# Key/value statistics of a hybrid encoder layer: GpSimd halves each group of squares before TensorE sums it

## The chip, the cores and the metric

The kernel runs on the 8 cores of one Trainium2 chip. Each core has TensorE (PE in the rows), VectorE (DVE), ScalarE (ACT), GpSimd (POOL) and SyncE (SP), which issues DMAs; GpSimd issues DMAs too. The metric is the device time in microseconds of the slowest core, from the first to the last instruction with what lies around them. All cores run the same program: each owns 1024 of the 8192 tokens, but computes keys and values of all 8192 for itself, so there is no exchange between cores.

## The reference

The reference is one layer of an encoder: RMS norm, one input projection, three branches (self-attention, gMLP, attention to memory tokens), gates, an output projection, and a squared-ReLU MLP. What matters here is the norm ahead of keys and values:

```python
def rms_norm(x, g):
    xf = x.astype(jnp.float32)
    y = xf * lax.rsqrt(jnp.mean(xf * xf, axis=-1, keepdims=True) + EPS)
    return (y * g.astype(jnp.float32)).astype(x.dtype)

h = rms_norm(x, norm_mix[l])          # x: (1, 8192, 2048)
proj = h @ w_in[l]
q, k, v, zg, qm, gate_logits = jnp.split(proj, SPLIT_IDX, axis=-1)
q = apply_axial_rope(rms_norm(q.reshape(B, S, N_Q_HEADS, HEAD_DIM), q_norm[l]), cos, sin)
k = apply_axial_rope(rms_norm(k.reshape(B, S, N_KV_HEADS, HEAD_DIM), k_norm[l]), cos, sin)
```

## The kernel before

The tokens are taken in 16 groups T of 512, each in two halves H = 2T and 2T + 1 of 256 tokens. A half of x stands transposed in one of four buffers `xs`, as 128 partitions x 16 channel blocks x 256 tokens in bf16. GpSimd loads it from f32 with a cast (`x_load`, L1911 in the rows): a load is issued when the half that was in its buffer has been multiplied and squared.

Keys and values of a group are four blocks `kv_mm(T, sub)` on TensorE, each of 16 matmuls with 512 columns (L360), one for each channel block and 128 tokens. The projection is of x without its norm; the factor of each token, 1/sqrt(mean of squares + eps), is applied when ScalarE copies the result out of PSUM (`kv_evac`, which needs `rtok`).

The mean of squares comes in four pieces j to a group: piece j is half j // 2, channel blocks 0 to 7 or 8 to 15. ScalarE squares pieces 0, 1 and 3 (128 x 2048 elements, L948), VectorE piece 2 (`square2`, L1212), into one of the two buffers `sqs[j % 2]`. TensorE then sums over channels in `stat_burst(T, j)`: for each of the two 128-token parts, eight matmuls with the squares as the weights and a column of ones, so that a piece is a burst of 16 matmuls of one column (L385). A square may overwrite its buffer when the burst of two pieces before is done. When the four bursts of a group are done, `stat_root` on ScalarE and `stat_recip` on VectorE give the factor.

The order on every engine is written out by hand. TensorE runs each burst between two blocks, one block behind:

```python
            if T > 0:
                kv_mm(T, 0)
                stat_burst(T, 2)
                kv_mm(T, 1)
                stat_burst(T, 3)
                kv_mm(T, 2)
            if nxt:
                stat_burst(T + 1, 0)
            if T > 0:
                kv_mm(T, 3)
            if nxt:
                stat_burst(T + 1, 1)
```

After them come the transposes of the keys of the group before (`k_tr`, L363, 8 matmuls). Group 0 is different: its blocks run while x and the weights arrive, and its four bursts and the first two of group 1 come one after another, ahead of `kv_mm(1, 0)`. VectorE's other work in the stage is the norm and the rotation of the keys (`k_rope_a`, `k_rope_b`: 12 operations with two inputs in SBUF a group, L1212), two sums (L1249), a copy (L1295), and the scaling of the q weights (L1313). SyncE loads the rotary tables and the q weights meanwhile.

Of the kernel before, what the change touches and what calls it, by code (L numbers as in the profile page):

```python
# [10 lines left out]
ALU = mybir.AluOpType  # L11
# [9 lines left out]
NT = 16  # L21
# [27 lines left out]
def build():  # L49
# [36 lines left out]
    def B(off_kb, shape, dt):  # L86

        if off_kb >= 108:
            off_kb += 0.5
        isz = 4 if dt == F32 else 2  # L90
        n = int(np.prod(shape))
        off = int(off_kb * 1024)
        assert off % 4 == 0 and off + n * isz <= ARENA_KB * 1024
        a = arena[:, off // 2: off // 2 + n * isz // 2]
        if dt == F32:
            a = a.bitcast(F32)
        if len(shape) == 2:
            a = a.rearrange("p (a b) -> p a b", b=shape[1])
        elif len(shape) == 3:
            a = a.rearrange("p (a b c) -> p a b c", b=shape[1], c=shape[2])  # L100
        return a
# [9 lines left out]
    def sg(name):  # L111

        if name not in sems:
            sems[name] = st.enter_context(nc.semaphore(name))
        return sems[name]
# [41 lines left out]
    sqs = [B(32, [8, 256], BF16), B(36, [8, 256], BF16)]  # L157
# [128 lines left out]
    def pr_at(p, n):  # L286

        return 7 * (NGP + p) + n
# [25 lines left out]
    def ring_of(n):  # L314
        return ring[RING_AT[n % 3]]

    def ring_sem(n):
        return sg(f"d_ring{RING_AT[n % 3]}")
# [4 lines left out]
    def ring_src(n):  # L323
        if n < 16:
            return wp5_d[n]
        return wout_d[n - 16]

    def ffn_src(f):
        g8, i = divmod(f, 8)
        return wup_d[g8 * 4 + i] if i < 4 else wdn_d[g8 * 4 + i - 4]  # L330
# [19 lines left out]
    def x_sem(H):  # L350
        return sg(f"d_xs{H % 4}")
# [4 lines left out]
    def tensor_program(pe):  # L356
        w = Gate(pe)
# [15 lines left out]
            i.then_inc(sg("kv_mm"), 1)  # L373

        def stat_burst(T, j):
            if j == 2:
                w.wait_ge(sg("sq_dve"), T + 1)
            else:
                w.wait_ge(sg("sq_act"), 3 * T + (1, 2, 0, 3)[j])
            if j == 0:  # L380
                w.wait_ge(sg("rt_sd"), T - 1)
            for s2 in range(2):
                o = 512 * (T % 2) + 2 * (j // 2) + s2
                for k in range(8):
                    i = pe.matmul(psum[:, o:o + 1], lhsT=sqs[j % 2][:, k, 128 * s2:128 * s2 + 128], rhs=ones[:, 0:1],  # L385
                                  start=j == 0 and s2 == 0 and k == 0, stop=j % 2 == 1 and k == 7, skip_group_check=True)
            i.then_inc(sg("burst"), 1)

        def stat_row(T):
# [28 lines left out]
        for j in range(4):  # L418
            stat_burst(0, j)
        for T in range(NT):  # L420
            nxt = T + 1 < NT
# [6 lines that stand above are left out]
                if T >= NT - 2:  # L428
                    stat_row(T)
# [7 lines that stand above are left out]
                k_tr(T - 1)  # L437
# [1469 lines left out]
    def gpsimd_program(pool):  # L1907
        w = Gate(pool)

        def load(out, in_, sem):  # L1910
            pool.dma_start(out=out, in_=in_).then_inc(sem, 16)  # L1911

        def x_load(H):
            if H >= 4:
                T, half = divmod(H - 4, 2)
                w.wait_ge(sg("kv_mm"), 4 * T + 2 * half + 2)
                w.wait_ge(sg("sq_act"), 3 * T + 2 + half)
                if half == 1:
                    w.wait_ge(sg("sq_dve"), T + 1)
            load(xs[H % 4], xT_all[H], x_sem(H))  # L1920

        def nh_power(n):

            w.wait_ge(sg("nh_ss"), n + 1)
            w.wait_ge(sg("nh_out"), n)
            pool.tensor_scalar(out=m_ss, in0=m_ss, scalar1=128.0 * EPS, scalar2=None, op0=ALU.add).then_inc(sg("p_eps"), 1)
            w.wait_ge(sg("p_eps"), n + 2)
            pool.tensor_tensor(out=m_rs, in0=m_ss, in1=m_half, op=ALU.pow).then_inc(sg("nh_rs"), 1)  # L1928

        def v_power(lo, hi):  # L1930
            w.wait_ge(sg("v_ss"), hi)
            pool.tensor_scalar(out=vss[:, lo:hi], in0=vss[:, lo:hi], scalar1=512.0 * EPS, scalar2=None, op0=ALU.add).then_inc(sg("p_eps"), 1)
            w.wait_ge(sg("p_eps"), 11 + hi // 4)
            pool.tensor_tensor(out=vrs[:, lo:hi], in0=vss[:, lo:hi], in1=m_half, op=ALU.pow).then_inc(sg("v_rs"), 1)

        def ring_load(n):
            m = n - 3
            if n == 0:
                w.wait_ge(sg("zu_mm"), 8)
            elif n == 1:  # L1940
                w.wait_ge(sg("zv_mm"), 8)
            elif n == 2:
                w.wait_ge(sg("m_out"), 8)
            elif m < OUT0:
                if m < 2:
                    w.wait_ge(sg("br_mm"), 6 * (m + 1))
                elif m % 2 == 0:
                    w.wait_ge(sg("pr"), 7 * (3 * (m // 2 - 1) + 2))
                else:
                    w.wait_ge(sg("br_mm"), 12 * (m // 2 + 1))  # L1950
                if m == OUT0 - 1:
                    w.wait_ge(sg("d_xres10"), 16)
                if m == 0:
                    w.wait_ge(sg("mix"), 8)
            load(ring_of(n).rearrange("p (a b) c -> p a (b c)", b=4), ring_src(n), ring_sem(n))

        for q in range(4):
            for hh in range(2):
                load(xs[hh][:, 4 * q:4 * q + 4], xT_all[hh][:, 4 * q:4 * q + 4, :], sg(f"d_x{hh}{q}"))
        x_load(2)  # L1960
        x_load(3)
        load(ident, ident_d, sg("d_ident"))
        for H in range(4, 2 * NT):
            x_load(H)
        w.wait_ge(sg("q_mm"), 8)
        load(wqm, wqm_d, sg("d_wqm"))
        load(wzu, wzu_d, sg("d_wzu"))
        w.wait_ge(sg("q_rope"), 8)
        load(wsT, wsT_d, sg("d_wsT"))
        w.wait_ge(sg("scores"), (12 * 64 - 1) // GS + 1)  # L1970
        load(wmkv[:, 0:8], wmkv_d[:, 0:8, :], sg("d_wmkv"))
        w.wait_ge(sg("mem_ms"), 1)
        pool.tensor_scalar(out=mem_ms, in0=mem_ms, scalar1=EPS, scalar2=None, op0=ALU.add).then_inc(sg("p_eps"), 1)
        w.wait_ge(sg("p_eps"), 1)
        pool.tensor_tensor(out=mem_rs, in0=mem_ms, in1=m_half[:, 0:2], op=ALU.pow).then_inc(sg("mem_rs"), 1)
        w.wait_ge(sg("scores"), NG)
        load(wmkv[:, 8:16], wmkv_d[:, 8:16, :], sg("d_wmkv"))
        for n in range(8):
            nh_power(n)
        w.wait_ge(sg("p3_mm"), 8)  # L1980
        load(wzv, wzv_d, sg("d_wzv"))
        nh_power(8)
        nh_power(9)
        ring_load(0)
        v_power(0, 4)
        ring_load(1)
        v_power(4, 8)
        for n in range(2, OUT0):
            ring_load(n)
        for n in range(OUT0, NRING):  # L1990
            ring_load(n)
        w.wait_ge(sg("br_mm"), 96)
        load(wo4.rearrange("p (a b) c -> p a (b c)", b=4), wout_d[3], sg("d_wo4"))
        for f in range(32):
            m = f - 2
            if f == 0:
                w.wait_ge(sg("out_mm"), 20)
            elif f == 1:
                w.wait_ge(sg("out_mm"), 28)
            elif m == 0:  # L2000
                w.wait_ge(sg("up_mm"), 8)
            else:
                w.wait_ge(sg("pr"), pr_at(last_of_load[m], 7))
            load(fring[f % 2].rearrange("p (a b) c -> p a (b c)", b=4), ffn_src(f), sg(f"d_ffn{f % 2}"))
# [107 lines left out]
    @block.gpsimd  # L2112
    def _(e):
        gpsimd_program(e)
# [110 lines left out]
```

## Time and profile before

| what | value |
|---|---|
| median of 3 runs | 2256.57 us (2256.46 to 2319.62) |
| the profiled execution | 2255.45 us, span of its slowest core 2253.9 us |
| spans of the 8 cores | 2251.5 to 2253.9 us, granted clock 0.995 to 0.996 |
| TensorE busy | 2186.5 us, 97% of the span |
| VectorE, ScalarE, GpSimd busy | 52%, 43%, 3% |
| the matmuls of one column (L385) | 1024 recorded, 34.6 us |

The key/value stage is the first eighth of the span. In a row of the timeline the first number is the start in us, the second the time of the instruction or of the run of like instructions, and the brackets hold the idle time of that engine ahead of it with what ended it. Matmuls are pipelined, so that the time of a run of them reaches a little into the next. A few matmul records can be missing.

### The profile page before, as it was taken

Reading aid. Unit: us, or ns where it says so; the run is one execution under the profiler, and the core shown is the slowest. Engines: PE = TensorE matmul, PEld = TensorE weight load, DVE = VectorE, ACT = ScalarE, POOL = GpSimd, SP = SyncE. Lnnn points to the kernel's source line nnn. Section 1 sums busy time; section 2 is a strip of 40 time slices with the busy share of each in tenths; the row PEclk is TensorE's granted clock in tenths of the full one; section 3 lists DMA queues with packets and bytes.
Section 4 is the critical chain, followed back from the end, with each engine's and each line's share of the span. In section 5 each row is a group of like instructions: output and inputs, shape, how many; then the busy total and the mean of one; then the engine's idle time right before and its main releaser. Section 6 shows DMA issues by size and latency. Waiting matters only on the chain.

```text
span 2253.9 us, 37103 instructions; the slowest of 8 cores (2251.5 to 2253.9 us)
## 1 busy us (share of the span) xinstructions
PE 2186.5 (97%) x14158; PEld 1148.3 (51%) x14416; DVE 1163.3 (52%) x1982; ACT 966.5 (43%) x1177; POOL 68.5 (3%) x127
## 2 busy tenths in 40 slices
PE   4999998999999999999999999999999999999999
PEld 2555545777777764544444444444444444444444
DVE  2766675111111124456666662477755765766576
ACT  3666647999999961411111111234014203302410
POOL 1000000000000001000000000000000000000000
PEclk8999999999999999999999999999999999999999
DMA  9999806100002122554445548545874784576575
GB/s 192 186 195 194 159 1 115 30 29 30 30 29 57 39 38 38 87 101 75 75 75 93 93 90 211 115 110 99 185 147 85 154 191 83 115 178 136 98 163 164
DMA packets 33915, 241.52 MB, mean 107 GB/s; under 512 B 3664, under 2 KB 4048, under 8 KB 16464
## 3 DMA queue, kind: packets, MB, share of 16 engines
q0 software_dynamic: 13968, 153.26, 40.4%
q1 hardware_dynamic: 19776, 85.88, 11.5%
q8 instruction: 119, 1.95, 0.3%
q14 instruction: 52, 0.43, 0.1%
HBM read 368.27 MB, written 24.12 MB: 174 GB/s over the span
## 4 chain that ended last, share of the span: by engine, by line
PE 75%; ACT 18%; DMA 3%; issue 2%; DVE 1%; POOL 0%; DVEq 0%; ACTq 0%; POOLq 0%
PE psum L880 32%; PE psum L360 30%; ACT arena L948 18%; PE psum L745 11%; DMA arena<-xT_all 2%; DVE arena L1212 1%; DMA arena<-wdn 1%; PE psum L385 1%; PE psum L363 1%; PE psum L500 0%; POOL arena L1911 0%; POOL arena L1928 0%; DVE arena L1357 0%; DVE arena L1441 0%; DVE arena L1333 0%
## 5 line engine op out<-in xcount | busy, mean ns | idle before, releaser
L360 PE MATMUL psum<-arena 128*128 128x512 bf16 (+2 forms) x4154 | 958.8, 373 | 41.2 <-DMA arena<-xT_all 21.7
L948 ACT ACTIVATE arena<-psum 128x1536 bf16<-128x1536 f32 (+3 forms) x570 | 601.6, 1174 | 884.2 <-PE psum L880 473.4
L880 PE MATMUL psum<-arena 128*128 128x512 bf16 x3403 | 747.2, 379 | 5.2 <-DVE arena L1212 1.5
L1212 DVE TENSOR_TENSOR arena<-arena 128x1024 bf16<-128x1024 bf16 (+7 forms) x1071 | 624.8, 626 | 77.5 <-PE psum L360 18.9
L360 PEld LDWEIGHTS psum<-arena 128*128 128x128 bf16 (+1 forms) x4320 | 392.0, 98 | 430.6 <-issue 45.1
L880 PEld LDWEIGHTS psum<-arena 128*128 128x128 bf16 x3472 | 339.0, 98 | 413.2 <-issue 5.8
L1212 DVE TENSOR_TENSOR arena<-arena,psum 128x512 f32<-128x512 f32 x462 | 317.0, 686 | 393.5 <-PE psum L880 180.4
L948 ACT ACTIVATE arena<-arena 128x512 bf16<-128x512 f32 (+4 forms) x378 | 285.9, 766 | 285.2 <-DVE arena L1212 213.8
L500 PEld LDWEIGHTS psum<-arena 128*128 128x128 bf16 x4096 | 261.1, 97 | 82.5 <-issue 2.4
L500 PE MATMUL psum<-arena 128*128 128x129 bf16 x4096 | 289.9, 219 | 0.3 <-ACT arena L948 0.3
L745 PE MATMUL psum<-arena 128*128 128x512 bf16 x1153 | 259.8, 379 | 3.7 <-DVE arena L1212 2.5
L1384 DVE COPY arena<-psum 128x129 f32<-128x129 f32 x16 | 4.7, 293 | 373.8 <-PE psum L500 373.8
L745 PEld LDWEIGHTS psum<-arena 128*128 128x128 bf16 x1176 | 114.9, 98 | 142.0 <-issue 3.9
L948 ACT ACTIVATE arena<-psum,arena 128x256 bf16<-128x256 f32 (+4 forms) x214 | 77.3, 437 | 73.2 <-PE psum L360 45.7
L1212 DVE TENSOR_TENSOR arena<-psum,arena 128x512 f32<-128x512 f32 (+2 forms) x98 | 61.0, 635 | 73.9 <-PE psum L880 58.9
L385 PEld LDWEIGHTS psum<-arena 128*128 128x128 bf16 x1024 | 34.7, 96 | 19.7 <-issue 6.0
L385 PE MATMUL psum<-arena 128*128 128x1 bf16 x1024 | 34.6, 163 | 5.8 <-ACT arena L948 4.7
L363 PE MATMUL psum<-arena 128*128 128x128 bf16 x328 | 26.4, 221 | 7.7 <-DVE arena L1212 5.7
L1249 DVE TENSOR_REDUCE arena<-arena 128x4 f32<-128x512 f32 x32 | 21.8, 682 | 20.4 <-ACT arena L948 19.7
L1911 POOL DMA_DIRECT2D arena<-xT_all x38 | 20.8, 560 | 235.6 <-PE psum L360 179.4
L363 PEld LDWEIGHTS psum<-arena 128*128 128x128 bf16 x328 | 20.5, 98 | 13.6 <-issue 9.0
L1377 DVE SCALAR_TENSOR_TENSOR arena<-arena 128x512 bf16<-128x512 f32 x32 | 22.1, 746 | 7.6 <-DMA arena<-xT_own 7.6
(52 smaller groups left out, 209.9 us busy)
## 6 DMA issues: line engine op xcount, KB each, us to landing
arena<-wp POOLq DMA_DIRECT2D x16, 2048.0 KB, 15.7
arena<-wup POOLq DMA_DIRECT2D x16, 2048.0 KB, 15.9
arena<-wdn POOLq DMA_DIRECT2D x16, 2048.0 KB, 18.8
arena<-xT_all POOLq DMA_DIRECT2D x30, 1024.0 KB, 13.1
outT<-arena SPq DMA_DIRECT2D x14, 1024.0 KB, 9.5
arena<-outT SPq DMA_DIRECT2D x12, 1024.0 KB, 22.8
arena<-hsum_d SPq DMA_DIRECT2D x9, 1024.0 KB, 6.8
arena<-wq SPq DMA_DIRECT2D x16, 512.0 KB, 16.1
```

The costliest lines, as they stand in the source:

```text
L360: return pe.matmul(out, lhsT=lhsT, rhs=rhs, start=start, stop=stop)
L363: return pe.transpose(out=out, in_=in_, identity=ident)
L385: i = pe.matmul(psum[:, o:o + 1], lhsT=sqs[j % 2][:, k, 128 * s2:128 * s2 + 128], rhs=ones[:, 0:1], start=j == 0 and s2 == 0 and k == 0, s ...
L500: m = pe.matmul(psum[:, out_at(j):out_at(j) + 129], lhsT=pp[g % 4][:, i, j * 128:(j + 1) * 128], rhs=V[:, kt, 128 * hk:128 * hk + 129], st ...
L745: m = pe.matmul(bank(at), lhsT=a[:, k], rhs=b[:, k], start=first and k == 0, stop=k == 7, skip_group_check=True)
L880: m = pe.matmul(bank(at), lhsT=a[:, k], rhs=b[:, k], start=start and k == ks[0], stop=k == 7, skip_group_check=True)
L948: return act.activation(out=out, in_=in_, func=func, **kw)
L1212: return dve.tensor_tensor(out=out, in0=in0, in1=in1, op=op)
L1249: dve.reduce_sum(out=k_ss[:, 4 * i:4 * i + 4], in_=src, axis=AX.X).then_inc(sg("k_ss"), 1)
L1377: dve.scalar_tensor_tensor(out=hT[:, 2 * q + c, t * 512:(t + 1) * 512], in0=xo[q % 2][:, c], scalar=g_mix[2 * q + c], in1=r_bc[t], op0=ALU ...
L1384: dve.tensor_copy(out=o_raw[u % 2][:, 3], in_=psum[:, 512 * 7:512 * 7 + 129]).then_inc(sg("o_raw"), 1)
L1911: pool.dma_start(out=out, in_=in_).then_inc(sem, 16)
```

## The change

`sq_add` is new. After each piece is squared, GpSimd adds the upper four of its eight channel blocks onto the lower four, in place and in bf16, and `stat_burst` multiplies only the four that are left: 8 matmuls of one column instead of 16. The burst waits for the add and no longer for the square. GpSimd's order is written out anew, since the adds stand between the loads of x.

```diff
--- before.py
+++ after.py
@@ -373,17 +373,14 @@
             i.then_inc(sg("kv_mm"), 1)
 
         def stat_burst(T, j):
-            if j == 2:
-                w.wait_ge(sg("sq_dve"), T + 1)
-            else:
-                w.wait_ge(sg("sq_act"), 3 * T + (1, 2, 0, 3)[j])
+            w.wait_ge(sg("sq_sum"), 4 * T + j + 1)
             if j == 0:
                 w.wait_ge(sg("rt_sd"), T - 1)
             for s2 in range(2):
                 o = 512 * (T % 2) + 2 * (j // 2) + s2
-                for k in range(8):
+                for k in range(4):
                     i = pe.matmul(psum[:, o:o + 1], lhsT=sqs[j % 2][:, k, 128 * s2:128 * s2 + 128], rhs=ones[:, 0:1],
-                                  start=j == 0 and s2 == 0 and k == 0, stop=j % 2 == 1 and k == 7, skip_group_check=True)
+                                  start=j == 0 and s2 == 0 and k == 0, stop=j % 2 == 1 and k == 3, skip_group_check=True)
             i.then_inc(sg("burst"), 1)
 
         def stat_row(T):
@@ -1919,6 +1916,14 @@
                     w.wait_ge(sg("sq_dve"), T + 1)
             load(xs[H % 4], xT_all[H], x_sem(H))
 
+        def sq_add(T, j):
+            if j == 2:
+                w.wait_ge(sg("sq_dve"), T + 1)
+            else:
+                w.wait_ge(sg("sq_act"), 3 * T + (1, 2, 0, 3)[j])
+            lo, hi = sqs[j % 2][:, 0:4], sqs[j % 2][:, 4:8]
+            pool.tensor_tensor(out=lo, in0=lo, in1=hi, op=ALU.add).then_inc(sg("sq_sum"), 1)
+
         def nh_power(n):
 
             w.wait_ge(sg("nh_ss"), n + 1)
@@ -1960,8 +1965,21 @@
         x_load(2)
         x_load(3)
         load(ident, ident_d, sg("d_ident"))
-        for H in range(4, 2 * NT):
-            x_load(H)
+        for j in range(4):
+            sq_add(0, j)
+        for T in range(NT):
+            if T > 0:
+                sq_add(T, 3)
+            if T + 1 < NT:
+                sq_add(T + 1, 0)
+            if T + 2 < NT:
+                x_load(2 * T + 4)
+            if T + 1 < NT:
+                sq_add(T + 1, 1)
+            if T + 2 < NT:
+                x_load(2 * T + 5)
+            if T + 1 < NT:
+                sq_add(T + 1, 2)
         w.wait_ge(sg("q_mm"), 8)
         load(wqm, wqm_d, sg("d_wqm"))
         load(wzu, wzu_d, sg("d_wzu"))
```

GpSimd's queue after the first loads, before, where the loads of halves 4 to 7 stand; each waits for matmuls and squares of the half that it overwrites:

```order
L1911 DMA arena<-xT_all 128x1024 x8
L1911 DMA arena<-xT_all 128x4096 x2
L1911 DMA arena<-ident 128x128
L1911 DMA arena<-xT_all 128x4096 [waits kv_mm,sq_act]
L1911 DMA arena<-xT_all 128x4096 [waits kv_mm,sq_act,sq_dve]
L1911 DMA arena<-xT_all 128x4096 [waits kv_mm,sq_act]
L1911 DMA arena<-xT_all 128x4096 [waits kv_mm,sq_act,sq_dve]
```

The same place now (the lines of the file have moved by a few):

```order
L1908 DMA arena<-ident 128x128
L1925 TENSOR_TENSOR arena<-arena 128x1024 [waits sq_act] x2
L1925 TENSOR_TENSOR arena<-arena 128x1024 [waits sq_dve]
L1925 TENSOR_TENSOR arena<-arena 128x1024 [waits sq_act] x2
L1908 DMA arena<-xT_all 128x4096 [waits kv_mm]
L1925 TENSOR_TENSOR arena<-arena 128x1024 [waits sq_act]
L1908 DMA arena<-xT_all 128x4096 [waits kv_mm]
L1925 TENSOR_TENSOR arena<-arena 128x1024 [waits sq_dve]
L1925 TENSOR_TENSOR arena<-arena 128x1024 [waits sq_act] x2
L1908 DMA arena<-xT_all 128x4096 [waits kv_mm]
```

The load of half 4 now stands behind the four adds of group 0 and the first of group 1; each later first load of a pair stands behind the first add of the next group, which waits for that group's first square.

TensorE's queue in group 1, before, from its first block to the third:

```order
L360 MATMUL psum<-arena 128x512 [waits d_xs2,kv_out]
L360 MATMUL psum<-arena 128x512 x15
L385 MATMUL psum<-arena 128x1 [waits sq_dve]
L385 MATMUL psum<-arena 128x1 x15
L360 MATMUL psum<-arena 128x512 [waits kv_out]
L360 MATMUL psum<-arena 128x512 x15
L385 MATMUL psum<-arena 128x1 [waits sq_act]
L385 MATMUL psum<-arena 128x1 x15
```

The same place now:

```order
L360 MATMUL psum<-arena 128x512 [waits d_xs2,kv_out]
L360 MATMUL psum<-arena 128x512 x15
L382 MATMUL psum<-arena 128x1 [waits sq_sum]
L382 MATMUL psum<-arena 128x1 x7
L360 MATMUL psum<-arena 128x512 [waits kv_out]
L360 MATMUL psum<-arena 128x512 x15
L382 MATMUL psum<-arena 128x1 [waits sq_sum]
L382 MATMUL psum<-arena 128x1 x7
```

Nothing changed its place on TensorE; each burst lost half of its matmuls, and its wait is for GpSimd. ScalarE, VectorE and SyncE keep their instructions and their order.

## Rows read from the trace of the kernel before

**Rows 1.** 120 to 160 us: busy us by engine, clock, DMA

```profile
120.00:160.00 40.00, 39.66 (x336) 20.73 (x340) 27.20 (x50) 26.35 (x40) 2.64 (x5) 1.00 1.01 192
```

**Rows 2.** TensorE by form, 90 to 250 us (busy us, mean ns)

```profile
L385 PE MATMUL psum<-arena 128*128 128x1 bf16 x656 | 22.2, 163 | 0.0
```

**Rows 3.** timeline of one group (start us, us, engine, line, operation)

```profile
118.93 1.91 ACT L948 ACTIVATE arena<-arena 128x2048 bf16<-128x2048 bf16 x1 [1.63 <-DMA arena<-xT_all]
...
121.63 0.54 PE L385 MATMUL psum<-arena 128*128 128x1 bf16 x16
...
122.40 0.53 POOL L1911 DMA_DIRECT2D arena<-xT_all  x1 [7.57 <-PE psum L360]
...
125.48 0.54 PE L385 MATMUL psum<-arena 128*128 128x1 bf16 x16
...
125.89 3.61 PE L360 MATMUL psum<-arena 128*128 128x512 bf16 x16
...
127.91 1.22 DVE L1212 TENSOR_TENSOR arena<-arena 128x2048 bf16<-128x2048 bf16 x1 [0.61 <-DMA arena<-xT_all]
...
130.50 0.53 POOL L1911 DMA_DIRECT2D arena<-xT_all  x1 [7.58 <-PE psum L360]
...
133.64 0.54 PE L385 MATMUL psum<-arena 128*128 128x1 bf16 x16
...
137.49 0.54 PE L385 MATMUL psum<-arena 128*128 128x1 bf16 x16
```

**Rows 4.** who waited for whom, 60 to 280 us (us, times, longest)

```profile
ACT arena L948 <- DMA arena<-xT_all: 13.8, 8, 2.6
```

**Rows 5.** loads of x, 60 to 284 us

```profile
DMA to landing us min/median/max: 11.2/13.0/14.5
```

**Rows 6.** timeline at the end of the stage

```profile
270.02 1.22 DVE L1212 TENSOR_TENSOR arena<-arena 128x2048 bf16<-128x2048 bf16 x1
...
277.27 0.54 PE L385 MATMUL psum<-arena 128*128 128x1 bf16 x16
```

**Rows 7.** GpSimd's and VectorE's operations by form, whole span

```profile
L1928 POOL TENSOR_TENSOR arena<-arena 128x4 f32<-128x4 f32 x10 | 10.4, 1035 | 1.5
...
L1212 DVE TENSOR_TENSOR arena<-arena 128x1024 bf16<-128x1024 bf16 x415 | 267.3, 685 | 7.0 <-DMA arena<-wdn 6.7 <-DMA arena<-wup 0.3
...
L1212 DVE TENSOR_TENSOR arena<-arena 128x1024 f32<-128x1024 f32 x10 | 12.2, 1224 | 0.8
...
L1212 DVE TENSOR_TENSOR arena<-arena 128x2048 f32<-128x2048 f32 x2 | 4.6, 2284 | 0.0
```

**Rows 8.** timeline of groups 0 and 1

```profile
40.48 1.23 DVE L1212 TENSOR_TENSOR arena<-arena 128x2048 bf16<-128x2048 bf16 x1 [14.06 <-PE psum L385]
...
40.87 1.91 ACT L948 ACTIVATE arena<-arena 128x2048 bf16<-128x2048 bf16 x1 [3.15 <-PE psum L385]
...
44.38 3.71 ACT L948 ACTIVATE arena<-arena 128x2048 bf16<-128x2048 bf16 x2 [0.48 <-DMA arena<-xT_all]
...
48.24 0.57 PE L385 MATMUL psum<-arena 128*128 128x1 bf16 x16 [1.23 <-ACT arena L948]
...
49.34 5.16 PE L360 MATMUL psum<-arena 128*128 128x512 bf16 x15 [0.54 <-ACT arena L948]
```

**Rows 9.** VectorE's operations by form, 90 to 250 us

```profile
L1212 DVE TENSOR_TENSOR arena<-arena 128x512 f32<-128x512 f32 x61 | 39.5, 689 | 2.1
...
L1212 DVE TENSOR_TENSOR arena<-arena 128x256 f32<-128x256 f32 x41 | 14.7, 420 | 2.1 <-DVE arena L1212 2.1
...
L1212 DVE TENSOR_TENSOR arena<-arena 128x512 bf16<-128x512 f32 x20 | 12.9, 689 | 1.0
...
L1212 DVE TENSOR_TENSOR arena<-arena 128x2048 bf16<-128x2048 bf16 x10 | 12.2, 1223 | 6.7 <-DMA arena<-xT_all 6.7
```

**Rows 10.** timeline near 937 us, GpSimd beside VectorE

```profile
936.98 1.04 POOL L1934 TENSOR_TENSOR arena<-arena 128x4 f32<-128x4 f32 x1
937.56 0.69 DVE L1212 TENSOR_TENSOR arena<-arena 128x512 bf16<-128x512 f32 x1
```

## The prediction

> **What bounds the kernel now.** First the stretches: from 120 to 160 us, in the middle of the key/value stage (groups 1 to 15, 49 to 290 us), TensorE is busy 39.66 of 40 us at the full granted clock, and the 16 DMA engines have a share of 1.01 [rows 1]. The stage is therefore limited by TensorE, with the loads just keeping up. Then the groups of instructions: between 90 and 250 us the statistics matmuls cost 22.2 us for 656, 34 ns each [rows 2]. Then the timeline of one group, to see who is late for whom [rows 3]. A group takes from the burst at 121.63 to that at 137.49, 15.86 us. Each burst of 16 stands between two blocks of 16 wide matmuls and none waits: block and burst take 3.85 us (121.63 to 125.48). The square of piece 2 on VectorE ends at 129.13 and its burst starts at 133.64, a slack of 4.5 us; the ScalarE square that starts at 118.93 ends at 120.84, with its burst at 125.48, 4.6 us of slack. That square had waited for its load, and so had seven others, 13.8 us together [rows 4]: the loads come with a few us to spare, no more. GpSimd in this stage only issues loads, with some 7 us idle before each.
>
> **What is removed.** 512 matmuls of one column. TensorE's part of a burst falls by 8 x 34 ns = 0.27 us at most. Of block and burst, 3.85 us here and again from 133.64 to 137.49, the 16 wide matmuls are recorded as 3.61 (the row at 125.89), so the burst costs at least 0.24 us and half of it is 0.12. I take 0.25, as the records follow each other at 34 ns. Over the 58 bursts that stand beside wide matmuls this is 14.5 us (7 to 15.7). It counts only while TensorE stays the last to arrive.
>
> **What the loads allow.** The DMA engines have no share left (1.01, above). A load of x takes 11.2 us to land at its quickest and 13.0 as a median [rows 5], while two are issued in each 15.86 us, so the queue rarely runs empty. The last group's piece 2 is squared from 270.02 and its burst is at 277.27 [rows 6]: even if TensorE were faster, this load would not land sooner, and 7 us is the most that can be gained at the end before a wait for it appears; with the add in between, less.
>
> **What is added: 64 adds on GpSimd.** Each has 1024 elements a partition, bf16, two inputs. The trace has no such instruction, so its price is bounded. Below: VectorE's own bf16 operation of that size, 0.7 us. GpSimd's two-input operation on 4 elements takes 1.04 us, though it computes a power; with the f32 row of VectorE for 1024 elements, 1.22 us, that is 2.3; with that for 2048 elements (as many as the add reads), 2.28, it is 3.3 [rows 7]. I take 2.3, since it uses GpSimd's own two-input row and a row of the right element count; the range keeps 0.7 and 3.3. The Trainium skill (GPSIMD Engine Reference, section 3.1) measures 4497 ns for a two-input add of 2048 fp32 elements, which by halving would be an estimate of 2.25 us; with it the sum would come out the same.
>
> **What hides it.** Each burst now waits for square plus add. At 2.3 us each add fits into the slack of 4.5 us. Tightest is piece 2, whose add stands behind the second load of the group on GpSimd's queue: that load waits for the fourth block of wide matmuls and is issued at 130.50, ends at 131.03, the add would end at 133.4, and the burst is due at 133.64 (0.25 us sooner once a burst is shorter). Nothing to spare, nothing lost. The first load of a group (122.40) now stands behind the add of the square that ended at 120.84, so it is issued at about 123.2, 0.8 us later; where the square comes later, up to 2 us. As the queue already holds the other load, that is hidden. Behind the adds on GpSimd there is nothing but these loads; SyncE's queue is not touched.
>
> **The start.** Group 0 has no cover. Before, VectorE squares from 40.48 to 41.7, ScalarE from 40.87 to 42.8, the root follows, two more squares from 44.38, the last burst is at 48.24 and the first wide block at 49.34 [rows 8]. Now: add of piece 2 to 44.0, add of piece 3 to 46.3, burst and root to 47.1, squares to 49.0 and 50.9, add to 51.3, the load of half 4 to 51.9, add to 54.2, burst, block at 54.9. This is +5.5 us (+1.5 with 0.7 us an add, +8 with 3.3). Half 4 lands at about 52 + 11.2 = 63, while its burst is due after three blocks, at about 67 to 68: 3 us of square and add still fit.
>
> **Do VectorE and GpSimd run beside each other?** VectorE's operations with two inputs in SBUF took 39.5 + 14.7 + 12.9 + 12.2 = 79.3 us in 160 us, or 7.9 us a group [rows 9]; four adds are 9.2 us. If they cannot run at once, a group takes at least 17.1 us, more than its 15.86, and the saving of TensorE is worth nothing. The only overlap in the trace of two such operations: GpSimd's power on 4 elements from 936.98 to 938.02, and VectorE's two-input operation from 937.56, which took its ordinary 0.69 us [rows 10]. So a GpSimd operation does not shut VectorE out for its whole length when it has 4 elements to read. But one that reads 2048 elements a partition asks for memory throughout. The unknown lies between no sharing and full turns. I take full turns: the row is of an operation whose reading is over in its first moments, and speaks of nothing longer. The Trainium skill (SBUF — State Buffer, "Who interferes with whom") says that a VectorE instruction with two SBUF inputs contends with a GpSimd instruction that reads SBUF, and that whoever starts first holds the port for the whole instruction. The row at 937.56 does not agree with "whole"; by that rule the sum is the one below, by the row alone it is that of the first rival.
>
> **The sum, with turns.** Start +5.5. From group 2 to group 15, 14 periods of 17.1 - 15.86 = +1.2: +17. A part of the bursts and of the waits that TensorE had at group ends is given back, about -2. Together +20: 2255.5 + 20 = 2275.5 for an execution like the profiled one (2255.45, its span 2253.9). The median of the runs, 2256.57, lies 1.1 above that execution, so the forecast is 2276.6. Everything after the stage is unchanged and moves along with it.
>
> **Rivals.**
> *Hidden.* The engines do not disturb each other, or the add is nearer 0.7 us. Then start +5.5 (or +1.5), TensorE -14.5, which gives 9 us less; but the loads were full before, and half 4 is issued later now, behind an add. The last half landed before 270.02, its new chain is 1.2 + 2.3 us of square and add, and the burst was at 277.27: with the load late by 3, only 1 to 2 us remain as a gain. So between 2247 and 2256, I say 2252. For it: the row at 937.56 and the slack of 4.5 us. Against it: 79 us of VectorE work between which 4 adds a group must find room.
> *GpSimd's queue or the turns grow beyond that.* The mechanism is the same place, the adds and VectorE's two-input work on one turn, with a dearer add. Loss of 45 us (2%) needs (45 - 7) / 14 = 2.7 us a group, a group of 18.6 us, an add of (18.6 - 7.9) / 4 = 2.7 us. At 3.3 us a group is 21.1 us: 14 x 5.2 + 8 = +81, 2337. For it: the load of x waits for the add and lands 11.2 to 13.0 us later, a loop of 1.9 + 2.3 + 12 us that is also above 16. Against it: it takes an add dearer than 2.7.
> *The full saving.* The loads can be quicker than they look, since TensorE set their pace, and the start costs little: -10 to -14, 2244.
> *The change doesn't do what it says.* The order of the instructions shows 8 matmuls where 16 stood and one add per burst, so this has no chance.
>
> **How the numbers follow.** Turns 0.50 (2262 to 2300), hidden 0.34, beyond 0.12 (over 2300), full saving 0.04. The predicted time is 2276.6. The range leaves out the full saving and most of what is over 2305: 2246 to 2305. The likeliest case's own range is 2262 to 2300. Two per cent, about what a measurement of this kernel can tell from no change, is 45 us: slower than 2301.7 has 0.12, faster than 2211.4 has 0.01, kept for what no case here gives, the rest 0.87.
>
> **What would show it.** In the profile after: the 8-matmul bursts at 34 ns each; the add's mean (2.3, with more when it waits for VectorE); VectorE's 128x512 f32 operations above their 0.69 us; the distance of like bursts, 17.1 us against 15.86 (about 15.0 for hidden with free loads); the first wide block of group 1 at about 54.9; TensorE waiting for GpSimd before the bursts. The prediction is wrong if VectorE's two-input operations keep 0.69 us while the adds run, or if the add takes under 1.9 us, since four of them and 7.9 us then fit into 15.5.

## The result and the profile after

The changed kernel takes 2279.0 us (median of 4 runs, 2277.6 to 2279.9) against 2256.5 us before: ratio 1.0101, 95% interval 1.0089 to 1.0113. It is slower by 22.5 us, within 2%; the forecast was 2276.6. The profiled execution took 2277.6 us, its cores 2270.2 to 2276.1 us (mean 2273.3; before 2251.5 to 2253.9, mean 2252.7). In some executions, whatever the kernel, two cores or a whole die have a lower granted clock and take longer; the spans and means below are of cores and executions without that, while the ratios of the timed runs hold a part of it, which widens their intervals.

The stretches of the core of the page (core 4), columns as in [rows 1]:

```profile
120.00:160.00 40.00, 34.48 (x237) 17.05 (x235) 37.51 (x50) 23.91 (x39) 21.82 (x14) 0.99 0.92 180
```

TensorE had been busy 39.66 of 40 us on core 0 (40.00 on core 4) and is now busy 34.48; VectorE went from 27.20 (28.53 on core 4) to 37.51, and the DMA engines from a share of 1.01 to 0.92. The stage has changed its bound from TensorE to VectorE. The waits between 60 and 300 us say the same (who waited for whom, us, times, longest):

```profile
ACT arena L945 <- DVE arena L1241: 44.2, 12, 4.9
...
PE psum L363 <- DVE arena L1209: 18.8, 13, 2.6
...
PE psum L382 <- POOL arena L1925: 4.1, 8, 2.6
```

ScalarE waits for VectorE's reciprocal (L1241), which stands behind the rotation of the keys, and TensorE waits for the rotated keys before it transposes them (L363). For the adds themselves TensorE waits 4.1 us in 8 bursts, almost nothing. The adds on GpSimd:

```profile
L1925 POOL TENSOR_TENSOR arena<-arena 128x1024 bf16<-128x1024 bf16 x64 | 145.6, 2283 | 96.6 <-ACT arena L945 56.0 <-DVE arena L1209 37.3 <-PE psum L360 3.1
```

One add takes 2.28 us on average; the shortest took 2.11. VectorE's operations between 90 and 250 us, the forms of [rows 9] and the scaling (L1310), the sums and the copies (mean ns of one in the second number behind the bar):

```profile
L1209 DVE TENSOR_TENSOR arena<-arena 128x512 f32<-128x512 f32 x54 | 64.8, 1239 | 2.0
L1209 DVE TENSOR_TENSOR arena<-arena 128x256 f32<-128x256 f32 x36 | 27.3, 817 | 1.9 <-DVE arena L1209 1.9
L1310 DVE TENSOR_SCALAR arena<-arena 128x1024 bf16<-128x1024 f32 x13 | 15.1, 1179 | 5.1 <-DMA arena<-wq 5.1
L1246 DVE TENSOR_REDUCE arena<-arena 128x4 f32<-128x512 f32 x18 | 12.2, 677 | 0.0
L1209 DVE TENSOR_TENSOR arena<-arena 128x512 bf16<-128x512 f32 x18 | 11.6, 688 | 0.9
L1209 DVE TENSOR_TENSOR arena<-arena 128x2048 bf16<-128x2048 bf16 x9 | 10.9, 1215 | 0.0
L1292 DVE COPY arena<-psum 128x1024 bf16<-128x1024 bf16 x9 | 6.1, 683 | 0.0
```

The f32 operations of 512 elements went from 689 to 1239 ns, those of 256 from 420 to 817. The scaling of the q weights, an operation with one tensor input from f32 to bf16, grew too, from 756 to 1179. The last two forms with two inputs (128x512 from f32 to bf16, and the square) kept their time because in the order of the group none of them falls beside an add. The sums (L1246) and the copies (L1292) kept theirs although 8 of 18 and 8 of 9 do fall beside one: 677 ns against 681 before, 683 against 684. So an add costs VectorE time only where the rotation or the scaling wants to run. How a single operation is lengthened can be seen where the timeline is cut so narrow that rows are not merged; the first row is GpSimd's add, the second VectorE's operation beside it:

```profile
128.81 2.11 POOL L1925 TENSOR_TENSOR arena<-arena 128x1024 bf16<-128x1024 bf16 x1
128.86 2.62 DVE L1209 TENSOR_TENSOR arena<-arena 128x512 f32<-128x512 f32 x1
```

GpSimd's add starts at 128.81, VectorE's operation 0.05 us later. The add ends at 130.92 in its shortest time. VectorE's ends at 131.48, 0.56 us after the add, as if it had waited for all of it and then run most of its usual 0.69. The next rows of a group, to be held against [rows 3]:

```profile
122.92 0.34 PE L382 MATMUL psum<-arena 128*128 128x1 bf16 x8
...
124.82 0.61 PE L363 MATMUL psum<-arena 128*128 128x128 bf16 x8 [1.55 <-DVE arena L1209]
...
128.86 6.35 DVE L1209 TENSOR_TENSOR arena<-arena 128x512 f32<-128x512 f32 x4
...
131.48 2.58 POOL L1925 TENSOR_TENSOR arena<-arena 128x1024 bf16<-128x1024 bf16 x1 [0.56 <-ACT arena L945]
...
139.95 0.34 PE L382 MATMUL psum<-arena 128*128 128x1 bf16 x8
```

This group, from 122.92 to 139.95, takes 17.03 us. Four operations of the rotation take 6.35 us instead of 2.69, and the add from 131.48, that now began in VectorE's turn, takes 2.58 instead of 2.11: each side waits for the other. Over many groups the loads of x tell the length; these are the first and last of those issued after 60 us, before (7 to 31) and after (6 to 31):

```profile
L1911 POOL DMA_DIRECT2D arena<-xT_all x25: 527/527/847, 66.7 to 257.0; - x25
```

```profile
L1908 POOL DMA_DIRECT2D arena<-xT_all x26: 567/567/570, 65.0 to 279.5; - x26
```

Before, 12 groups lie between half 7 and half 31: 190.3 us, 15.86 each. After, half 7 was issued at 70.06, so that the 12 groups took 209.4 us, 17.45 each. Core 4 is the slowest here; over the eight cores a group takes 17.11 to 17.45 us, 17.21 as a mean, where each of the eight had 15.86 before. What sets core 4 apart is one group of 21.08 us, in which VectorE waited 5.1 us for the q weights (the row of L1310 above). At the start, the first wide block of group 1 (in [rows 8] at 49.34 on core 0) began on core 4 at 47.99 before and now here:

```profile
52.78 5.77 PE L360 MATMUL psum<-arena 128*128 128x512 bf16 x16
```

On that core the span grew from 2251.9 to 2276.1, by 24.2 us: 4.8 up to this block, 20.4 from there to the last burst of the stage, and 1.1 less behind it. As a mean of the eight cores it grew by 20.6: 4.4, 16.8 and 0.6 less.

### The profile page after: what moved, and what is told of

Its sections match the earlier page's. It is cut to its first block, busy times and chain, and to the rows that moved or that the text cites. A ratio compares the mean times of both kernels' runs of the same rounds, so it can differ in the third digit from the quotient of the medians.

```text
span 2276.1 us, 36423 instructions; the slowest of 8 cores (2270.2 to 2276.1 us)
## 1 busy us (share of the span) xinstructions
PE 2195.3 (96%) x13904; PEld 1136.3 (50%) x13904; DVE 1237.2 (54%) x1982; ACT 966.2 (42%) x1177; POOL 214.0 (9%) x191
## 4 chain that ended last, share of the span: by engine, by line
PE 67%; ACT 20%; DVE 6%; issue 3%; DMA 3%; POOL 1%; DVEq 0%; ACTq 0%; SPq 0%; POOLq 0%
PE psum L877 32%; PE psum L360 22%; ACT arena L945 20%; PE psum L742 11%; DVE arena L1209 6%; DMA arena<-xT_all 2%; DMA arena<-wq 1%; PE psum L363 1%; PE psum L497 0%; POOL arena L1925 0%; DVE arena L1310 0%; POOL arena L1908 0%; DVEq L34 0%; PE psum L382 0%; DVE arena L1259 0%
## 5 line engine op out<-in xcount | busy, mean ns | idle before, releaser
L360 PE MATMUL psum<-arena 128*128 128x512 bf16 (+2 forms) x4320 | 989.8, 374 | 30.1 <-DMA arena<-xT_all 21.9
L1209 DVE TENSOR_TENSOR arena<-arena 128x1024 bf16<-128x1024 bf16 (+7 forms) x1071 | 696.6, 693 | 63.5 <-PE psum L360 18.9
L877 PEld LDWEIGHTS psum<-arena 128*128 128x128 bf16 x3472 | 339.0, 98 | 412.8 <-issue 5.4
L497 PEld LDWEIGHTS psum<-arena 128*128 128x128 bf16 x4096 | 260.4, 97 | 82.3 <-issue 1.9
L742 PEld LDWEIGHTS psum<-arena 128*128 128x128 bf16 x1176 | 114.8, 98 | 142.0 <-issue 3.9
L1925 POOL TENSOR_TENSOR arena<-arena 128x1024 bf16<-128x1024 bf16 x64 | 145.6, 2283 | 96.6 <-ACT arena L945 56.0
L363 PE MATMUL psum<-arena 128*128 128x128 bf16 x328 | 27.2, 225 | 26.5 <-DVE arena L1209 24.5
L1908 POOL DMA_DIRECT2D arena<-wup x16 | 8.4, 527 | 448.3 <-PE psum L877 307.7
L1908 POOL DMA_DIRECT2D arena<-wdn x16 | 8.4, 528 | 380.4 <-PE psum L877 380.4
L1908 POOL DMA_DIRECT2D arena<-wp x16 | 8.7, 543 | 364.1 <-PE psum L360 203.7
L382 PE MATMUL psum<-arena 128*128 128x1 bf16 x512 | 21.7, 164 | 16.6 <-POOL arena L1925 16.3
## 6 DMA issues: line engine op xcount, KB each, us to landing
arena<-outT SPq DMA_DIRECT2D x12, 1024.0 KB, 21.7
```

The costliest lines, as they stand in the source:

```text
L360: return pe.matmul(out, lhsT=lhsT, rhs=rhs, start=start, stop=stop)
L363: return pe.transpose(out=out, in_=in_, identity=ident)
L497: m = pe.matmul(psum[:, out_at(j):out_at(j) + 129], lhsT=pp[g % 4][:, i, j * 128:(j + 1) * 128], rhs=V[:, kt, 128 * hk:128 * hk + 129], st ...
L742: m = pe.matmul(bank(at), lhsT=a[:, k], rhs=b[:, k], start=first and k == 0, stop=k == 7, skip_group_check=True)
L877: m = pe.matmul(bank(at), lhsT=a[:, k], rhs=b[:, k], start=start and k == ks[0], stop=k == 7, skip_group_check=True)
L1209: return dve.tensor_tensor(out=out, in0=in0, in1=in1, op=op)
```

## The experiments

Two theories stood against each other. **Turns**: a GpSimd add and a VectorE operation with two inputs in SBUF do not run at once, so that VectorE becomes the bound. **Queue and latency**: the add ahead of each burst, and the adds ahead of the loads in GpSimd's order, make TensorE late. Each run below is an edit of the kernel before or of the changed one.

**The removed half without the add.** The kernel before with this edit:

```diff
-                for k in range(8):
+                for k in range(4):
```

(and `stop` at k == 3). 

> The kernel before with 8 matmuls in each burst instead of 16 and no add (the statistics leave out the upper half of each piece, so the norms of keys, values and queries are of half the channels). It shows what the removed matmuls are worth when nothing is paid for them. If TensorE sets the pace, a group falls from 15.86 us to about 15.0 and the time by 10 to 15 us (2242 to 2247). If the loads were as near to the bound as the full DMA share says, a group stays above 15.4 us and the time falls by 2 to 6 us (2250 to 2254), with squares that wait for loads.

The timed runs say ratio 0.9992 (0.9935 to 1.005), which decides nothing. The cores 4 to 7 of the profiled execution have spans of 2243.1 to 2249.9, mean 2247.0, 5.7 us under the 2252.7 before, and five whole executions have the same mean. Over 12 groups the loads came 15.43 to 15.75 us apart on these cores, so that the second case of the expectation held on average, but not in its form: in most groups like bursts lie 15.06 us apart (0.80 less, or 0.20 for each burst, as 0.34 and 0.54 us for its rows say), and one to three groups a core are longer, up to 21.7 us. Such a group on core 5:

```profile
223.83 0.75 DVE L1313 TENSOR_SCALAR arena<-arena 128x1024 bf16<-128x1024 f32 x1 [6.64 <-DMA arena<-wq]
...
228.23 0.34 PE L385 MATMUL psum<-arena 128*128 128x1 bf16 x8 [2.39 <-ACT arena L948]
```

VectorE stood 6.64 us before a scaling whose q weights had not landed; its sum, ScalarE's root that waits for the sum, and TensorE's burst that waits for the root came late one after another. The same stands ahead of the long groups of cores 4, 6 and 7, with waits of 5.0 to 7.0 us. Squares waited for x too (13.9 us in 8 times on core 5), within their slack. So it is the loads that take back half of the gain, but those of the q weights, in the middle of VectorE's order; that moving the scaling would give the gain back was not tried. By this run the change could win some 6 us at best.

**The adds beside.** The changed kernel with full bursts that wait for the squares, and the add's result in a buffer that nobody reads:

```diff
-            pool.tensor_tensor(out=lo, in0=lo, in1=hi, op=ALU.add).then_inc(sg("sq_sum"), 1)
+            w.wait_ge(sg("sq_sum"), 4 * T + j)
+            pool.tensor_tensor(out=spare, in0=lo, in1=hi, op=ALU.add).then_inc(sg("sq_sum"), 1)
```

> The changed kernel's 64 adds in the same places of GpSimd's queue, but into a spare buffer that nobody reads; the bursts have their 16 matmuls again and wait for the squares alone (a square that overwrites a buffer waits for the add too). If VectorE and GpSimd take turns, VectorE's 128x512 f32 operations stay at about 1.24 us on average, a group stays near 17.0 us and the time is 14 to 22 us over the kernel before (2271 to 2279). If instead the add's time ahead of each burst is what costs, VectorE may be slower without harm, a group is back at 15.9 us and the time within 3 us of before.

The timed ratio is 1.0041 (0.9999 to 1.0083). The spans of the eight cores are 2269.7 to 2273.9, mean 2271.7, 19.0 us over before. No burst waited for its add, and yet the stage is as slow as in the changed kernel. The engines from 90 to 250 us, on the slowest core (VectorE is the third), and its 512-element operations:

```profile
90.00:250.00 160.00, 147.53 (x1233) 76.79 (x1232) 149.11 (x178) 93.17 (x137) 96.58 (x55) 0.98 0.90 177
```

```profile
L1215 DVE TENSOR_TENSOR arena<-arena 128x512 f32<-128x512 f32 x54 | 62.3, 1195 | 2.4 <-DVE arena L1266 0.5
```

VectorE is busy 149.11 of 160 us (before 110.22 on core 0, changed 146.41 on core 4). The latency of the add ahead of a burst is not the cause. The order of GpSimd's queue was still that of the changed kernel, so that part of the rival stayed open.

**One input instead of two.** As above, with another GpSimd instruction of the same size:

```diff
+            pool.tensor_scalar(out=spare, in0=lo, scalar1=1.0, scalar2=None, op0=ALU.mult).then_inc(sg("sq_sum"), 1)
```

> As the run with the adds beside, but each add is a GpSimd multiplication of the lower four blocks by 1.0, which has one input (result unused). If what stands in GpSimd's queue delays the loads, this does so by its own time. If turns are taken with any GpSimd operation that reads SBUF, VectorE's two-input operations are still lengthened, by up to the time of this one (1.1 to 1.3 us expected); four of them and 7.9 us are about 12.7 us, so a group stays at 15.9 to 16.1 us and the time within 4 us of before. If only a two-input GpSimd operation disturbs VectorE, its 128x512 f32 operations are at 0.69 us.

Cores 0 to 5 have 2251.9 to 2263.8, mean 2257.5, 4.8 us over before (timed: 1.0017, 0.9962 to 1.0072). GpSimd's and VectorE's rows on core 1, whose span was 2251.9:

```profile
L1933 POOL TENSOR_SCALAR arena<-arena x64: 2767/2782/3287, 25.9 to 275.8; 128x1024 bf16<-128x1024 bf16 x64
```

```profile
L1215 DVE TENSOR_TENSOR arena<-arena 128x512 f32<-128x512 f32 x60 | 50.9, 888 | 2.5 <-DVE arena L1266 0.5
```

The expectation had its time wrong: the one-input multiplication takes at least 2.77 us, more than the add's 2.11. That makes the run a sharper one. GpSimd's queue is occupied for longer than by the adds, before the same loads, and still most groups keep their 15.86 us; the 4.8 us come from the start (1.6) and from single longer groups on some of the cores. So the queue can account for 5 of the 19 us at the very most, and it is not the cause of the loss. VectorE's operation is at 888 ns, between 689 and 1195: it is disturbed, but not held for the other's whole length. On core 1 a multiplication ran from 122.23 to 124.99; the VectorE operation that started within it, at 122.37, ended at 123.81, and the two behind it took their usual 0.68 and 0.69 us although it was still running when they began.

**Less VectorE work.** The changed kernel without 4 of the 12 two-input operations of the key rotation (the gain of the key norm and the product with the cosine are left out):

```diff
-            for i in range(2):
-                qn = gh(k_qn[:, 2 * i:2 * i + 2])
-                tt_(qn, qn, bc(g_k.unsqueeze(1), [128, 4, 128]), ALU.mult).then_inc(step.up(), 1)
...
-            for f in range(2):
-                q = g4(k_qn)[:, :, :, 64 * f:64 * f + 64]
-                tt_(q, q, k_tab(T, 0, f, 0, 64), ALU.mult).then_inc(step.up(), 1)
```

> The changed kernel with 4 of the 12 two-input VectorE operations of each group's key rotation left out (the gain of the key norm and the cosine product, so keys are wrong). If turns between VectorE and GpSimd set the group, 7.9 - 2.8 + 9.2 = 14.3 us is below TensorE's part, a group falls from 17.0 to 15.0 to 15.6 us and the time to 2250 to 2261. If the latency of the adds or their place ahead of the loads set it, VectorE's load does not matter and the time stays at 2275 to 2281.

Spans 2247.4 to 2260.7, mean 2253.5: 19.8 us of the 20.6 are back as a mean of the cores, with all 64 adds, their place and their waits unchanged (timed 0.9976, 0.9929 to 1.0023). A group takes 15.32 to 16.28 us, on some cores longer than expected, and the slowest core, 2263.4 us as a median, is just above the expected 2261. Before the change VectorE's load was no bound; with the adds it is.

**Half as long adds.** `lo, hi = lo[:, 0:2], hi[:, 0:2]` ahead of the changed kernel's add. 

> The changed kernel with adds of 512 elements a partition instead of 1024 (channel blocks 0 and 1 get 4 and 5; 6 and 7 are left out of the statistics, which are wrong). An add should take 1.1 to 1.2 us. If turns set the group, 7.9 + 1.0 + 4 x 1.15 = 13.5 us is under TensorE's part and a group falls from 17.3 to 15.0 to 15.9 us, the spans by 18 to 30 us against the changed kernel, to 2246 to 2256. If it is the number of adds and their waits, not their length, the group stays above 16.5 us.

An add took 1.26 us on average on core 3, the spans are 2244.8 to 2254.3, mean 2248.4, and VectorE is busy 134.9 of 160 us there (timed 0.9985, 0.9953 to 1.0017). The length of the adds decides, not their number.

**Three, two and one add to a group.** A function says which pieces are added; the others have 16 matmuls and wait for their square:

```diff
+    def added(T, j):
+        return 4 * T + j >= 6 and j != 2
...
+            if not added(T, j):
+                return
```

(for two: `j in (1, 3)`; for one: `j == 3`.) 

> Adds for pieces 0, 1 and 3, not for VectorE's own piece 2, and none before group 1's piece 3. By turns: 7.9 for VectorE's two-input operations, 1.0 for the scaling of the q weights and 3 x 2.2 = 6.6 for the adds are 15.5 us, just under TensorE's 15.3 to 15.9, so with imperfect fit a group is 15.9 to 16.4 us and the profiled spans 2250 to 2262: most of the loss comes with the fourth add. If each add cost its share alike, a group would be 15.86 + 0.75 x 1.45 = 16.95 us and the spans 2265 to 2270.

> Adds for pieces 1 and 3 alone (from group 1's piece 3 on), with 8 matmuls in their bursts; pieces 0 and 2 have 16 matmuls and no add. If turns are the cause, VectorE's two-input work with its scaling of the q weights and two adds are 7.9 + 1.0 + 4.6 = 13.5 us, below a group's 15.9, so the loss is gone; TensorE saves 2 x 0.2 = 0.4 us a group, and the loads allow some of it: 2 to 6 us less than before (2250 to 2254 on a chip where before has 2256.5), undisturbed cores at 2246 to 2252 in the profile. If each add costs a quarter of the loss, the group is at 16.5 us and the time 8 to 10 us over before.

> Adds for piece 3 alone (from group 1 on), 8 matmuls in its burst and 16 in the other three. By turns: 7.9 + 1.0 + 2.3 = 11.2 us, far from the bound; TensorE saves 0.2 us a group, 3 us in all: 1 to 3 us less than before. If each add costs its share of the loss, about 3 us more than before.

> The kernel with one add to a group once more, beside the kernel before on another chip, since its first interval held both a gain and none. By the group of 15.66 us seen in its trace against 15.86, 3 us of gain: ratio 0.998 to 0.999. If that was the chip, the ratio is 1.000 or more.

| adds to a group | group by core, us | VectorE busy by core, 90 to 250 us | spans, mean of the cores (executions) | slowest core, median of these | ratio of the timed runs |
|---|---|---|---|---|---|
| 0 (before) | 15.86 | 110.2 to 111.2 | 2252.7 (21) | 2256.1 | |
| 1 | 15.66 to 15.86 | 119.7 to 127.9 | 2250.1 (9) | 2254.3 | 0.9973 (0.994 to 1.0007) |
| 1, once more | 15.66 | 126.4 to 128.3 | 2250.0 (10) | 2255.3 | 1.0004 (0.9986 to 1.0022) |
| 2 | 15.46 to 16.63 | 128.4 to 145.5 | 2250.2 (10) | 2257.4 | 0.9981 (0.9947 to 1.0015) |
| 3 | 16.62 to 16.77 | 149.9 to 150.0 | 2262.7 (2) | 2266.4 | none |
| 4, from group 1's piece 3 on (below) | 17.26 to 17.55 | 145.7 to 150.2 | 2270.8 (8) | 2274.7 | 1.0062 (1.0029 to 1.0094) |
| 4 (changed) | 17.11 to 17.45 | 146.4 to 150.3 | 2273.9 (4) | 2279.0 | 1.0101 (1.0089 to 1.0113) |

The loss is not spread evenly over the adds, as a price of each would be: one and two adds cost nothing that can be seen, the third 12.5 us and the fourth, with the start left alone like in the others, 8 more. That is what a bound does that is reached between two and three. The expectation for three (2250 to 2262) was missed by a little at its upper end (2262.5 in the profiled execution, a group of 16.7 where 15.9 to 16.4 was expected), in the middle between the theories' values; the section on the prediction says why. The expectations for two were met by the mean of the cores, but not by the slowest core: most groups take 15.46 us there too, and after a wait of VectorE for the q weights (7.2 us on core 6) single ones take up to 22.9. One add to a group has 2 to 3 us under before as a mean of the cores. Its second measurement was meant for another chip and ran on the same one, and as the intervals of the timed runs hold no change, no version is shown to beat the kernel before.

**The start left out.** `added` is `4 * T + j >= 6`, so that only pieces with matmuls beside them are added. 

> The changed kernel, but the four pieces of group 0 and the first two of group 1 are not added: their bursts have 16 matmuls and wait for the squares. If the start costs what the prediction put on it, the first wide block of group 1 begins 5 to 5.5 us sooner and so does all that follows: the profiled spans fall by 4 to 6 us against the changed kernel's, to 2265 to 2271 on undisturbed cores, with groups of 17.2 to 17.4 us as before. If VectorE's turns set everything and the start was slack anyway, they fall by under 2 us.

The first wide block of group 1 came on core 4 at 49.03 instead of 52.78, but the fifth, after the first full group, at 68.08 instead of 70.40, and the spans are 2267.9 to 2272.8, mean 2270.4: 2.9 us less, not 4 to 6 (3.1 over all executions of the table; the slowest core gains 4.4). Part of what the start gives is lost at the next wait, since that group is already set by VectorE: ahead of the fifth block TensorE waited 1.66 us for the rotated keys, in the changed kernel 0.27.

## Why the prediction was right, and where it was not

**What bounds the kernel, and the saving.** Right that TensorE was the bound and that its saving would not reach the end. A burst of 8 takes 0.34 us where 16 took 0.54, so the saving on TensorE was 0.20 us a burst, not 0.25, and 11.6 us in all, not 14.5. For what the loads allow, the size was right (7 us at most was forecast, 5.7 measured without any price), but not the load: the forecast watched the loads of x, and the waits that reached TensorE began with VectorE waiting for the q weights. The forecast does not mention these, though VectorE of core 0 already waited for them before (12.8 us in 6 times, 60 to 280 us).

**The add.** 2.3 us was taken between 0.7 and 3.3; it is 2.28 on average and 2.11 when it doesn't wait. The way to it, a power's row plus a row of VectorE, was a guess that came out well. The Trainium skill's 4497 ns for 2048 fp32 elements (GPSIMD Engine Reference, section 3.1), halved to an estimate of 2.25, agrees with this bf16 add.

**What hides it.** Right: TensorE waited 4.1 us for adds between 60 and 300 us, and the run with the adds beside shows that the wait ahead of the bursts plays no part.

**The start.** +5.5 us was worked out; the first wide block came 4.6 and 4.8 us later on cores 0 and 4, and 4.4 as a mean of the cores. By the run without it, it is worth 3 us at the end.

**The turns.** The forecast's choice, against the row at 937.56 [rows 10], was right: VectorE's two-input operation waited for the whole of an add. The Trainium skill (SBUF — State Buffer, "Who interferes with whom") states that such an operation contends with a GpSimd instruction that reads SBUF, and that the first holds the port for its whole instruction; for two-input GpSimd operations the trace agrees (2.62 us beside an add that ends 0.56 us earlier). For the one-input operation of 2.77 us the "whole" does not hold: the operation at 122.37 took 1.44 us, and those behind it ran at their usual time while the multiplication still ran. The row at 937.56 showed nothing of a long add, as was argued. It was not the only overlap, as the forecast has it: the power at 936.98 itself began within a VectorE two-input operation that ran from 936.78 to 937.46, and neither was lengthened.

**The group.** 17.1 us was forecast, and 17.11 to 17.45 by core were measured, 17.21 as a mean. The number is right, but in part by luck, as two things in its working failed. It left out the scaling of the q weights, which has one tensor input and takes turns as well: 756 ns before, 1179 now, 13 times in 160 us; with it the sum is 18.1. And it added the adds in full to the two-input operations and took the rest of VectorE's work as free. The run with three adds shows that this is not the law: by it, scaling included, a group would be 15.5 us, it was 16.7, with VectorE full. What must fit is VectorE's whole list, and the time for which it is held. Before, it is busy 10.9 us of a group (110.22 of 160 us, at 15.86). With one add that is 12.5 (127.6 of 160, on most cores), with two 14.1 (core 5, where VectorE had no long wait for the q weights), with three 15.6, with four 16.0; with three and with four it is idle for 1.1 us of a group on most cores. So each of the first three adds costs VectorE 1.5 to 1.6 us of its 2.1 to 2.3, and the fourth, that of piece 2, 0.4: it runs mostly while VectorE copies and sums. At four adds the two errors, each add counted in full (some 4 us too much) and VectorE's scalings, sums, copies and gaps not at all (some 4 too little), nearly cancel.

**The end.** -2 us was to be given back in the stage, where it can't be told from the groups: from the first wide block to the last burst the mean of the cores grew by 16.8 us, where +17 - 2 was forecast, and what follows took 0.6 less. The mean of the cores grew by 20.6, which is the forecast's +20 almost to the us, with the start 1.1 too large and the rest 1.2 too small. The slowest core grew by 22.5 in the timed runs, as the cores lie further apart than before (2270.2 to 2276.1 against 2251.5 to 2253.9); a spread of this kind was no term of the sum.

**The rivals.** "Hidden" assumed no disturbance, which the rows of VectorE exclude. "Beyond" needed an add over 2.7 us. Its loop of load, square and add did not close: a load lands in 12.2 us as a median on core 0, where it was 13.0 [rows 5], and in 10.3 on core 4, where it was 11.0, as the DMA engines are no longer full.

## What to carry to other kernels

Before work is given to GpSimd because it is idle, look at what VectorE does meanwhile. An add of 2.1 to 2.3 us on GpSimd cost VectorE some 1.6 us where it fell beside the rotation, and 0.4 where it fell mostly beside copies and sums. Add that to the busy time of VectorE's whole list in the stage, and see whether it still fits into the period that another engine sets: up to that point (two adds here) it is free, and beyond it the period grows (15.9 us, then 16.7, then 17.4 as means of the cores). And see what else holds the gain back: without any add, less than 6 of the 11.6 us of shorter bursts reached the end, as VectorE's order had it wait for the q weights.

## What the runs showed of the hardware

GpSimd's multiplication of 1024 bf16 elements by a constant took 2.77 us at least, longer than the two-input add of as many (2.11), and yet it slowed VectorE's 512-element operations only to 888 ns, where the add brought them to 1195 to 1239. VectorE's sums and copies were not slowed beside an add at all.

While VectorE was the bound, TensorE had a mean granted clock of 0.97 to 0.98 between 90 and 250 us instead of 1.00. Behind one of its longer waits, of 2.19 us, its next block was slow (core 4):

```profile
159.50 0.97 PE L363 MATMUL psum<-arena 128*128 128x128 bf16 x8 [2.19 <-DVE arena L1209]
160.26 4.97 PE L360 MATMUL psum<-arena 128*128 128x512 bf16 x16
```

The block took 4.97 us instead of 3.61, with a granted clock of 0.63 from 160 to 164 us and of 1.00 from 164 on, so partly at the lower of the two levels, 1.2 GHz. The group around it took 19.06 us and the next only 15.50, together 0.5 us more than two of 17.02, so most of the delay was made up in the next group.
